# Indirect stores of the experts' rows from GpSimd, and the whole table of rows zeroed

## The diff under test

GpSimd stores a unit's tile with one indirect transfer, whose 128 target rows are computed on VectorE: a slot that is used has its own place in the table, and an unused slot has 2^20 added, which is out of bounds, so that it is not written. ScalarE issues no stores any more. In program order GpSimd's store of unit n stands behind its gather for unit n + 5 and ahead of the gather for unit n + 6. VectorE no longer waits for earlier stores in the first three units. One transfer on ScalarE's queue zeroes all 3648 rows of the table at the head of the feed-forward, in place of 2112 rows on SyncE's. Some semaphores are taken from a longer list of spare ones (that hunk is left out).

```diff
@@ -1386,6 +1387,7 @@
 
             @block.scalar
             def _(act):
+                act.dma_start(c.expert_out[:, :], c.ios["zeros"].partition_broadcast(SLOTS)).then_inc(zeros_in, 16)
                 act.wait_ge(cond_in, 48)
                 nc.scalar.activation(CR[:, :, :], CR[:, :, :], ACT.Silu).then_inc(cond_silu, 1)
                 for j in range(PLAIN):
@@ -1524,9 +1526,6 @@
                     sp.dma_start(CR[:, v, :], c.ios[name].partition_broadcast(P)).then_inc(cond_in, 16)
                 sp.dma_start(BA[:, :], c.ios["b_ada"]).then_inc(cond_in, 16)
 
-                written = UNITS[0].least * UNITS[0].cap
-                sp.dma_start(c.expert_out[written:, :], c.ios["zeros"].partition_broadcast(SLOTS - written))\
-                    .then_inc(zeros_in, 16)
                 ring.uses += len(order)
                 ring.feed(sp, ring.uses + Ring.SLOTS)
                 sp.wait_ge(zeros_in, 16)
@@ -1692,9 +1691,10 @@
 NKEY = 2 * NEXP
 FAR = 4096.0
 NOWHERE = 8192
+UNUSED = 2.0 ** 20
 KAT = {}
 for _name, _width in (("desc", NEXP), ("order", NEXP), ("inner", NEXP), ("caps", NSTEP), ("iota", P), ("movable", NKEY), ("expert", NKEY), ("stream", NKEY),
-                      ("number", 1), ("half", 1)):
+                      ("number", 1), ("own_row", 1), ("half", 1)):
     KAT[_name] = slice(sum(_s.stop - _s.start for _s in KAT.values()), 0)
     KAT[_name] = slice(KAT[_name].start, KAT[_name].start + _width)
 NK = KAT["half"].stop
@@ -2681,6 +2681,8 @@
                 dve.drain()
                 v.tensor_tensor(R.gate[:, 1, 0:nt], R.gate[:, 0, 0:nt], small(3), ALU.mult)
 
+                v.tensor_scalar(R.own_row[:, 0:nblk], count[:, 0:nblk], float(cap * units_of.groups), const("own_row"),
+                                ALU.mult, ALU.add)
                 rank_ready.wait(dve, 1)
                 counts = ps[:, 6, nt * NEXP:(nt + 1) * NEXP]
                 v.tensor_tensor(CB[:, :, :], counts.unsqueeze(2).broadcast_to([P, NEXP, steps]),
@@ -2857,6 +2859,8 @@
         self.slot, self.gate = sb("slots", [P, 2, TT], U32), sb("expert_gates", [P, 2, TT])
         self.index, self.plan = sb("slot_index", [P, UNITS[l].most], U32), sb("expert_plan", [1, NTABLE * UNITS[l].most], U32)
         self.rounds = sb("unit_rounds", [P, 2], U32)
+        self.own_row, self.unused = sb("own_row", [P, UNITS[l].most]), sb("unused_slots", [P, UNITS[l].most])
+        self.store_row = sb("store_row", [P, UNITS[l].most], U32)
         self.rows = self.piece(NSTREAM * cols)
         self.rows_of = lambda b: self.rows[:, b * cols:(b + 1) * cols]
         self.affine = [self.piece(D // 2) for n in range(2)]
@@ -2902,7 +2906,7 @@
         def sb(name, shape, dt=F32):
             return ctx.enter_context(nc.sbuf_tensor(f"{name}_{l}", shape, dt))
 
-        IDX = sb("gather_index", [P, NSTREAM], U32)
+        IDX, TO = sb("gather_index", [P, NSTREAM], U32), sb("scatter_index", [P, NSTREAM], U32)
         XT = R.piece(NSTREAM * tiles * P).rearrange("p (b k s) -> p b k s", b=NSTREAM, k=tiles)
         YS = R.piece(NSTREAM * cols).rearrange("p (b n) -> p b n", b=NSTREAM)
         if quarters:
@@ -2915,24 +2919,24 @@
         affine_used = c.sig("residual_rows_used")
         THIRD = sb("third_stream_weights", [P, 4 if quarters else 3, Ring.WORDS])
         sm = lambda n: Signal(c.sem(f"moe{l}_{n}"))
-        again = lambda n: c.spare.pop(0) if len(c.spare) > 5 - 5 * l else sm(n)
+        again = lambda n: c.spare.pop(0) if len(c.spare) > 3 - 3 * l else sm(n)
         XS, part_rows, gathered = R.rows_of, R.part_rows, R.gathered
-        y_out = [sm("y_stored0"), c.spare.pop(), c.spare.pop()]
+        y_out = [sm(f"y_stored{b}") for b in range(NSTREAM)]
         landed = [sm(f"weights_landed{m}") for m in range(3)]
         third_landed = [c.spare.pop() for _ in range(3)]
-        x_turned, x_copied = sm("x_turned"), again("x_copied")
+        x_turned, x_copied = again("x_turned"), again("x_copied")
         w1_done, w3_done, silu, hidden = sm("w1_done"), sm("w3_done"), again("silu_ready"), again("hidden_ready")
         h_turned, h_copied = again("hidden_turned"), again("hidden_copied")
         y_done, y_copied = sm("y_done"), again("y_copied")
         counted = (x_turned, x_copied, w1_done, w3_done, silu, hidden, h_turned, h_copied, y_done, y_copied)
         third_copied = c.sig("third_stream_copied")
-        primed = [(s, PRIMED) for s in counted] + [(s, 1) for s in y_out + [third_copied]] + [(s, 16) for s in landed]
+        primed = [(s, PRIMED) for s in counted] + [(third_copied, 1)] + [(s, 16) for s in landed]
         for s, n in primed:
             s.passed(n)
         first_chunk = ring.uses
         slot0 = [ring.slot(first_chunk + m) for m in range(3)]
         all_stored, all_landed = c.sig("moe_all_stored"), c.sig("moe_all_landed")
-        out_rows = c.expert_out.rearrange("(b s) d -> b s d", s=cap)
+        out_rows = c.expert_out.rearrange("t (h n) -> (t h) n", h=groups)
         entry = lambda table, n: R.plan[0:1, bass.ds(n + table * units.most, 1)]
         gated = lambda b: ps[hidden_rows, 2 + b, 0:256]
         linear = lambda b: ps[64:128, 2 + b, 0:256] if quarters else ps[:, 2 + b, 256:512]
@@ -2954,6 +2958,15 @@
                                             bounds_check=groups * units.tokens - 1, oob_is_err=False)\
                         .then_inc(gathered[b].sem, 16)
 
+                def store(it, b):
+                    n = it * NSTREAM + b
+                    y_copied.wait(pool, n + 1)
+                    nc.gpsimd.tensor_copy(TO[:, b:b + 1], R.store_row[:, bass.ds(n, 1)])
+                    pool.drain()
+                    pool.indirect_dma_start(out_rows, bass.IndirectOffsetOnAxis(TO[:, b:b + 1], 0), YS[:, b, :], None,
+                                            bounds_check=units.most * cap * groups - 1, oob_is_err=False)\
+                        .then_inc(y_out[b].sem, 16)
+
                 def residual(h):
                     R.affine_in.wait(pool, 32 * h + 32)
                     for n, op in enumerate((ALU.mult, ALU.add)):
@@ -2967,14 +2980,24 @@
                 last = rounds(pool)
                 for b in range(NSTREAM):
                     gather(0, b)
+                store(0, 0)
                 residual(0)
                 for b in range(NSTREAM):
                     gather(1, b)
+                    store((b + 1) // NSTREAM, (b + 1) % NSTREAM)
                 residual(1)
                 pool.drain()
                 with pool.Fori(2, last) as it:
                     for b in range(NSTREAM):
                         gather(it, b)
+                        store(it + (b + 1) // NSTREAM - 1, (b + 1) % NSTREAM)
+                for b in range(1, NSTREAM):
+                    store(last - 1, b)
+                for b in range(NSTREAM):
+                    store(last, b)
+                for b in range(NSTREAM):
+                    y_out[b].wait(pool, last * 16 + 16)
+                pool.sem_inc(all_stored.sem, 1)
 
             @block.tensor
             def _(pe):
@@ -3102,12 +3125,6 @@
                 def finished(n):
                     y_done.wait(act, n + 1)
 
-                def store(n, b, it):
-                    y_copied.wait(act, n + 1)
-                    for o in range(groups):
-                        act.dma_start(out_rows[bass.ds(n, 1)].rearrange("b s d -> s (b d)")[:, units.part(o)],
-                                      YS[units.rows(o), b, :]).then_inc(y_out[b].sem, 16)
-
                 for m, src in enumerate(third(0, range(3))):
                     load(m, src)
                 w3_done.wait(act, 1)
@@ -3128,10 +3145,10 @@
                             if not quarters:
                                 load(0, w1)
                             load(1, w3)
-                        finished(n)
+                        if b == 2:
+                            finished(n)
                         if b == 2:
                             load(2, w2)
-                        store(n, b, it)
 
                 turn_of_streams(0)
                 affine_used.wait(act, 1)
@@ -3142,11 +3159,6 @@
                     n = last * NSTREAM + b
                     if b < 2:
                         gate(n + 1, b + 1)
-                    finished(n)
-                    store(n, b, last)
-                for b in range(NSTREAM):
-                    y_out[b].wait(act, last * (16 * groups) + 16 * groups)
-                act.sem_inc(all_stored.sem, 1)
 
             @block.vector
             def _(dve):
@@ -3160,7 +3172,8 @@
 
                 def weigh(it, b):
                     n = it * NSTREAM + b
-                    y_out[b].wait(dve, it * (16 * groups))
+                    if not (isinstance(it, int) and it == 0):
+                        y_out[b].wait(dve, it * 16)
                     if not quarters:
                         v.tensor_copy(NOW[:, b:b + 1], CTX[:, bass.ds(n, 1)])
                         dve.drain()
@@ -3201,6 +3214,9 @@
```

(11 more changed lines are left out.)

## The computation

```python
def hier_moe(h, w_rg, b_rg, w_re, b_re, w1, w3, w2):
    ...
    e_val, e_idx = lax.top_k(e_logit, TOP_K)            # TOP_K = 2
    gates = p_group[:, None] * jax.nn.softmax(e_val, axis=-1)
    expert = g_idx * EXP_PER_GROUP + e_idx
    ...
    xs = h[slot_tok].reshape(n_blocks, MOE_BLOCK, d_)

    def run(args):
        xb, e = args
        return (jax.nn.silu(xb @ w1[e]) * (xb @ w3[e])) @ w2[e]     # 1024 -> 512 -> 1024

    ys = lax.map(run, (xs, block_e)).reshape(-1, d_)
    return jnp.zeros_like(h).at[slot_tok].add(ys * slot_gate[:, None])
```

## Baseline

| | us |
|---|---|
| median of 3 runs | 2904.06 (2895.28 to 2904.76) |
| profiled execution | 2897.28, span 2894.4 |
| busy: TensorE / VectorE / ScalarE / GpSimd | 2561.7 (89%) / 1354.0 (47%) / 617.0 (21%) / 587.1 (20%) |
| gathers of units' rows (L2952, GpSimd) | 87, mean 1100 ns each |

### Its profile

How to read it: one execution, slowest core, us unless ns; L and a number is a source line. 1 busy time by engine, 2 the same in 40 slices (tenths; PEclk the granted TensorE clock), 3 DMA queues, 4 the chain that set the end, 5 groups by cost and what they waited for, 6 DMA issues and landing times. The chain is left out here.

```text
span 2894.4 us, 45610 instructions
## 1 busy us (share of the span) xinstructions
PE 2561.7 (89%) x17041; PEld 1722.9 (60%) x17042; DVE 1354.0 (47%) x2641; ACT 617.0 (21%) x1331; POOL 587.1 (20%) x596
## 2 busy tenths in 40 slices
PE   7999999999999999999978999889789885898764
PEld 6877856578886475556645555445358663454332
DVE  6752357427998962346453222222334743232223
ACT  3540158321000012107341000000031732000001
POOL 3432112004442001220203310010113022222111
PEclk9999899999999999999998999999889996899887
DMA  4223321118544753003028889999740327899996
GB/s 148 95 103 92 143 74 31 62 59 228 200 172 185 292 190 117 11 8 146 1 95 336 357 351 421 402 411 393 290 170 17 137 75 285 341 377 385 399 419 245
DMA packets 141485, 597.89 MB, mean 207 GB/s; under 512 B 22705, under 2 KB 43470, under 8 KB 94770
## 3 DMA queue, kind: packets, MB, share of 16 engines
q1 hardware_dynamic: 89856, 360.35, 32.8%
q10 hardware_dynamic: 42818, 214.92, 18.6%
q0 software_dynamic: 8688, 21.00, 2.0%
HBM read 577.26 MB, written 33.75 MB: 211 GB/s over the span
## 5 line engine op out<-in xcount | busy, mean ns | idle before, releaser
L1440 DVE SCALAR_TENSOR_TENSOR psum<-weight_ring,condition_rows 128x1024 f32<-128x1024 f32 x192 | 268.1, 1396 | 16.0 <-issue 0.9
L268 PE MATMUL psum<-weight_ring 128*128 128x256 f32 (+1 forms) x896 | 221.2, 397 | 3.3 <-POOL weight_ring L253 3.3
L3019 PE MATMUL psum<-weight_ring,residual 128*32 128x256 f32 x2176 | 143.1, 408 | 77.7 <-DMA weight_ring<-in_w_dram 48.5
L3008 PE MATMUL psum<-weight_ring,residual 128*64 128x256 f32 x1792 | 205.6, 383 | 0.5 <-issue 0.5
L268 PEld LDWEIGHTS psum<-weight_ring 128*128 128x128 f32 x896 | 169.9, 190 | 43.2 <-issue 4.6
L3008 PEld LDWEIGHTS psum<-weight_ring,residual 128*64 128x64 f32 x1792 | 127.3, 138 | 76.5 <-issue 16.9
L174 PE MATMUL psum<-ffn_hidden,weight_ring 128*128 128x512 f32 (+1 forms) x440 | 153.3, 511 | 4.1 <-DVE ffn_hidden L1485 4.1
L2952 POOL DMA_INDIRECT residual<-token_rows,gather_index x87 | 95.7, 1100 | 298.8 <-issue 281.4
L3019 PEld LDWEIGHTS psum<-weight_ring,residual 128*32 128x32 f32 x2176 | 72.9, 116 | 132.1 <-issue 97.6
L3008 PE MATMUL psum<-third_stream_weights,residual 128*64 128x256 f32 x896 | 118.0, 423 | 36.9 <-DMA third_stream_weights<-in_w_dram 36.8
L174 PEld LDWEIGHTS psum<-ffn_hidden,weight_ring 128*128 128x128 f32 x440 | 84.2, 192 | 73.1 <-issue 68.6
(11 more groups left out here) (536 smaller groups left out, 4654.2 us busy)
## 6 DMA issues: line engine op xcount, KB each, us to landing
third_stream_weights<-in_w_dram ACTq DMA_DIRECT2D x93, 2048.0 KB, 14.5
weight_ring<-in_w_dram SPq DMA_DIRECT2D x84, 2048.0 KB, 17.5
weight_ring<-in_w_ada_dram SPq DMA_DIRECT2D x24, 2048.0 KB, 8.4
weight_ring<-in_w_ffn_dram SPq DMA_DIRECT2D x11, 2048.0 KB, 12.4
weight_ring<-in_w_rnn_dram SPq DMA_DIRECT2D x8, 1536.0 KB, 6.6
weight_ring<-in_w_att_dram SPq DMA_DIRECT2D x6, 2048.0 KB, 8.0
weight_ring<-in_w_in_dram SPq DMA_DIRECT2D x6, 2048.0 KB, 8.8
weight_ring<-in_w_down_dram SPq DMA_DIRECT2D x8, 1408.0 KB, 6.1
```

Source lines behind the costliest of these rows:

```text
L268: last = c.nc.tensor.matmul(to, weights[:, k * P:(k + 1) * P], rhs[:, k], start=(starts and k == 0), stop=(stops and k == KH - 1), skip_gr ...
L1440: last = v.scalar_tensor_tensor(out=product, in0=w[:, t], scalar=1.0, in1=CR[:, n, :], op0=ALU.mult, op1=ALU.mult, accum_out=c.mod[:, i // ...
L3008: last = nc.tensor.matmul(ps[units.rows(o), 2 + b, 256 * m:256 * (m + 1)], XT[:, b, k % tiles, units.rows(k // tiles)], w[:, k, 256 * o:25 ...
L3019: last = nc.tensor.matmul(ps[units.rows(2 * m + o), 2 + b, 0:256], XT[:, b, k % tiles, units.rows(k // tiles)], w[:, k, 256 * o:256 * (o + ...
```

## Measured

Change in run time: +6.3%.

| | before | after |
|---|---|---|
| median, us | 2902.91 | 3083.44 (3081.94 to 3084.8) |
| ratio to before, 95% interval | 1 | 1.0628 (1.0612 to 1.0643) |
| span of the profiled execution, us | 2894.4 | 3082.6 |
| first expert matmul of layer 0 to the last, us | 534.5 | 577.6 |
| the same in layer 1, us | 432.0 | 565.0 |

The kernel became 6.3% slower. The last two lines of the table are differences of start times of matmuls in the two traces. Of the 188.2 us between the spans, 43.1 lie in layer 0's expert stage, 133.0 in layer 1's, 5.2 behind it, and the other 6.9 ahead of and between the two stages.

A forecast was written before the change was run, and what follows sets the result against it. The prediction took transfers to bound the expert stages: -12 us for unwritten bytes and +2 us at the stage ends gave -10 us from 2904.1, with a little more for dearer stores: 2891 us, range 2872 to 2909.

The forecast's parts named there:

- 93 indirect stores on GpSimd, 1.1 us each, in a stage where it is busy 9 us in 100: hidden.: Expert stages: GpSimd's added indirect stores, priced by the gathers at about 1.1 us each, were to add no time.
- Transfers bound the expert stages; 7.2 MB fewer are worth two thirds of 17.4 us.: Expert stages: 1152 + 608 rows no longer written, 17.4 us at 414 GB/s, two thirds counted: 12 us gained.
- the further 3 us that the forecast took off for stores dearer than loads: Expert stages: a little more gain, as stores may cost more per byte than loads, like the zeros; forecast 2891 us.
- The stores' move costs 2 us at the ends.: Each expert stage's end waits for a last store issued by GpSimd instead of ScalarE: about 1 us each, 2 in all.
- The larger zeroing stalls nothing: Feed-forward: zeroed rows grow from 2112 to 3648, 79 us of transfers beside the weights; no stall expected.
- the strongest way to a slower kernel: Feed-forward: larger zeroing delays weights, half of 33 us shows, about 2920 us; slower by over 0.3% had chance 0.12.

## Review

### Why the prediction was wrong

The forecast was 2891 us, a gain of about 12 us; measured were 3083.4 us, a loss of 181 us. **The main cause: each of GpSimd's indirect transfers stands behind a drain, and the drain waits until GpSimd's earlier indirect transfers have landed** (it ended 0.50 us after their last packet, in the median). One such transfer per unit had room: the kernel before takes 2901.2 us without its drains, as much as with them. Two per unit, one behind the other with their landing times, take longer than the kernel had needed for a unit. With the index columns made by VectorE and the drains left out, all else of the change in place, the kernel took 2912.5 us, and TensorE's wait for gathered rows fell from 204.0 to 4.2 us. With the drains alone put back into that kernel it took 3089.0 us (one execution).

- *"93 indirect stores on GpSimd, 1.1 us each, in a stage where it is busy 9 us in 100: hidden."* This step failed: it took the stores as hidden behind the rest, at the price of their issue alone. The 1.1 us are the issue; with its drain, a transfer holds GpSimd until the one ahead has landed. The drains took 298.2 us before and 953.5 us after. The record of a drain starts with the issue ahead of it, and 0.78 us (median) pass from its end to the next issue. In layer 0 the 81 drains and these pieces come to 480.5 + 63.2 = 543.7 us of a stage of 577.6 us, in layer 1 the 99 come to 473.0 + 77.2 = 550.2 of 565.0 us. So GpSimd set the pace, though it counts as 18 us busy from 1850 to 1950 us and 25 us from 2650 to 2750 us. Layer 1 lost more (133 of 188 us) since its units had taken 8.5 us (432.0 / 51), against 12.7 us (534.5 / 42) in layer 0.
- The sign was in the profile of the kernel before, in the line of the gathers:

```profile
L2952 POOL DMA_INDIRECT residual<-token_rows,gather_index x87 | 95.7, 1100 | 298.8 <-issue 281.4
```

  87 gathers had 281.4 us of "issue" before them, 3.2 us each, though the issue of the 20 gathers behind the stages, which have no drain between them, shows 5.5 us in all. The drain's time is in no busy figure. The forecast took the 1100 ns and left the 281.4 us: the 1.1 us are this line's mean of one gather.
- *"Transfers bound the expert stages; 7.2 MB fewer are worth two thirds of 17.4 us."* The runs agree with the mechanism, and the size was somewhat high: with the drains away, leaving the unused slots out was worth about 8.3 us (2912.5 against 2920.75 us with every slot stored), or 1.2 us per MB. That is under the 2.4 us per MB of 414 GB/s, so nothing here bears out the further 3 us that the forecast took off for stores dearer than loads. What the bytes were worth in the changed kernel itself wasn't measured; in a stretch of its layer 1 the transfers ran at 270 GB/s, in place of 390, so they were not the limit there.
- *"The stores' move costs 2 us at the ends."* Too small. With no drains in the loops, and the one behind each layer's last store moved ahead of the last five, the kernel still took 2905.3 us, 1.0019 of before (1.0008 to 1.0031), 3.6 us more than the kernel before on the same chip. So, with about 8 us saved in bytes, the rest of the change costs about 12 us, an estimate, even without waiting drains. In it are the stores' move to GpSimd and VectorE's additional index columns, which no run tells apart. At the end of layer 1, from the last weighed tile to the first gather of two rows for each token, it is 4.2 us before and 8.2 us in the changed kernel. Inside the stages, with every slot stored from GpSimd and no drains in the loops, the profiled execution took 973.3 us, against 966.5 us before (that kernel, and the two variants of it that still store from ScalarE, lie between 961.9 and 966.5). TensorE's waits for weights were 127.4 us there, against 115.8.
- *"The larger zeroing stalls nothing"*, and its opposite as the strongest way to a slower kernel, 2920 us. The step held: 14592 KB landed in 88.7 us beside the weights (the forecast had 79), TensorE was 48.6 of 50 us busy there, and the kernel before with the larger zeroing alone took 2902.9 us, against 2902.6. The rival named was the wrong one.
- TensorE's clock fell with it. Its granted mean went from 0.944 to 0.919 of full speed. From 2650 to 2750 us, in layer 1, it read 0.81 in place of 0.91, with TensorE 68 us busy in place of 78 and the clock changing between its two levels, 2.4 and 1.2 GHz, in both. The mean of a 128x256 matmul on the ring's weights in layer 1 rose from 408 to 454 ns; without drains in the loops it was 423 ns. This is no cause beside the drains as far as the traces show: 169 of GpSimd's 180 index copies started at once behind the transfer ahead, waiting for nothing of TensorE's. What the lower clock added is not measured.

That the stores' change of queue gave no bandwidth agrees with the Trainium skill, "DMA: Bandwidth & Descriptors", section "Issuing engines are not separate DMA queues": transfers of all issuing engines run on the same 16 engines, and more issuers save only sequencer time. The traces agree: with every slot stored by GpSimd and no drains in the loops, the stages took 539.2 and 434.1 us, no less than the 534.5 and 432.0 us with the stores on ScalarE.

The Trainium skill, "DMA: Bandwidth & Descriptors", section "Anatomy of one DMA — SWDGE (gpsimd) path", puts about 2.0 us of fixed cost on each transfer that GpSimd issues, most of it the wait for the landing to be confirmed, not setup. To this it adds the bytes at 436 GB/s: an estimate by it is 2.3 us for a store of layer 0, whose used rows are 150 KB on average, and 2.2 us for one of layer 1 with 82 KB. In the changed kernel a store took 6.7 us (median) from issue to landing in layer 0, where the DMA engines were 0.91 busy from 1850 to 1950 us, and 2.8 us in layer 1, where they were 0.69 busy from 2650 to 2750 us. With a drain behind it, this time is time in which GpSimd can issue nothing else.

### What to carry to other kernels

Before you give an engine more indirect transfers, read what stands between two of them, not only what one issue costs: idle time put down to "issue" with a drain in the program there can be a wait for a landing. A drain ahead of an indirect transfer, meant for the tiny copy that makes its index column, made gather and store run strictly in turn here. Let another engine make the column and signal it with a semaphore that is counted anyway: that took the changed kernel from 3083.4 to 2912.5 us. And weigh what moving a store saves against what it costs: even without the drains this kernel was no faster than the one that stores from ScalarE.

### What the runs showed of the hardware

- GpSimd's drain between an elementwise copy and an indirect transfer ended 0.50 us (median of 174) after the last packet of the earlier indirect transfers, whether it took 1.7 or 8.9 us. With no packet in flight it took 0.26 to 0.34 us in 36 of 39 cases. Eight indirect gathers in a row without drains went out 1.25 us apart.
- Not settled: the one drain directly behind a layer's last indirect store held GpSimd for 7.1 us in layer 0 and 8.5 us in layer 1, 4.6 and 6.4 us past the last packet. Moved ahead of the last five stores it took 10.8 and 10.2 us, 3.2 and 3.9 us past the last packet. Why these ended so much later behind the packets than the others isn't known. Without it at the end of layer 1, the next stage's first gather came 3.4 us after the last store's issue began, in place of 9.5 us.
- An index out of bounds moved nothing in stores either. The software queue moved 31.5 MB, with 21.0 MB before; the used rows are (1536 + 1024) x 4 KB = 10.5 MB. With every slot stored it moved 38.7 MB.
